# First norm's factor by a diagonal product, weights loaded first, gates and keys behind the first block

### What does this kernel compute?

```python
h = x
xn = rmsnorm(h, norm_mix_g)                      # (h * r) * g, r = rsqrt(mean(h*h) + eps)
proj = xn @ w_in                                 # 2048 x 7176
bc, cc, uc, q, k, v, o, gates = split(proj)
y_conv = bc * causal_conv3(cc * uc, conv_w)
gates = gates + mlstm_gate_b                     # the last 8 columns of proj
hm = rmsnorm(mlstm_chunkwise(q, k, v, gates), mlstm_norm_g)
h = h + concat(y_conv, sigmoid(o) * hm) @ w_out
h = h + peer(rmsnorm(h, norm_ffn_g), peer_wq, peer_keys, peer_u, peer_v)
h = h + sigmoid(rmsnorm(h, norm_ple_g) @ ple_w_gate) * (p @ ple_w_proj)
out = rmsnorm(h, norm_final_g)
```

### What was edited?

VectorE forms xn = h * g for the first norm; the factor 1/root is multiplied into the identity, and TensorE's product of xn with that diagonal matrix takes the place of the transposition. The squares go to unused rows, since xn is written at the same time. SyncE issues the first four weight quarters right behind x and the gain; the gate weights go out on ScalarE's queue, the other small loads behind the weights. The products for the taps, p, gates and keys stand between block 0 and block 1, in banks 4 to 7, and block 0 stands outside the loop. Raw keys and p lie in other buffers, and ScalarE rounds block 1's first two quarters before it waits for the gates.

```diff
--- before.py
+++ after.py
@@ -136,8 +136,7 @@
         state = big[:, 0:2 * H * HW].rearrange("p (h d e) -> p h d e", h=H, d=2)
         num = big[:, 2 * H * HW:4 * H * HW].rearrange("p (a h e) -> p a h e", a=TT, h=H)
 
-        keys_raw = qT.rearrange("p c t -> p (c t)").rearrange("p (a c) -> p a c", c=P)
-        p_raw = big[:, CT * S:CT * S + TT * PLE].rearrange("p (a c) -> p a c", a=TT)
+        keys_raw = zT.rearrange("p c t -> p (c t)").rearrange("p (a c) -> p a c", c=P)
 
         u_rows = [big[:, i * D:(i + 1) * D] for i in range(G)]
         v_rows = [big[:, (G + i) * D:(G + i + 1) * D] for i in range(G)]
@@ -152,6 +151,8 @@
         ple_rows = scores1[:, 0:D // NK, :].rearrange("p a n -> p (a n)")
         tmp = sb("tmp", [P, 1024])
 
+        p_raw = scores0[:, 0, :, :].rearrange("p h s -> p (h s)").rearrange("p (a c) -> p a c", a=TT)
+        unread = [a.rearrange("p c t -> p (c t)") for a in (qT, kT)]
         pw = scores0[:, :, :, :].rearrange("p a h s -> p (a h) s")
         diag_e = scores1[:, 0:TT * H, :]
         scT = diag_e
@@ -171,6 +172,7 @@
         cols = sb("cols", [P, TAPS, CT])
         gw = tmp[:, 256:256 + KT * 2 * H].rearrange("p (k n) -> p k n", k=KT)
         gw_split = sb("gw_split", [P, KT, 2, 2 * H], F32R)
+        rstd_diag = tmp[:, 512:512 + TT * P].rearrange("p (t n) -> p t n", t=TT)
         gT = tmp[0:4 * H, 0:S]
         gb = sb("gb", [P, 2 * H])
         eps = sb("eps", [P, 1])
@@ -237,6 +239,7 @@
         sum_ready = sem("sum_ready")
         sq_done = sem("sq_done")
         xn_ready = sem("xn_ready")
+        rstd_ready = sem("rstd_ready")
         tr_mm = sem("tr_mm")
         xT_a = sem("xT_a")
         xT_v = sem("xT_v")
@@ -315,26 +318,25 @@
             sp.dma_start(h[:, 0, :], x[0:P, :]).then_inc(x_in[0], 16)
             sp.dma_start(g_rows, g_mix.to_broadcast([P, D])).then_inc(gain_in[0], 16)
             sp.dma_start(h[:, 1, :], x[P:2 * P, :]).then_inc(x_in[1], 16)
-            sp.dma_start(gw, w_in[:, GATES_AT:GATES_AT + 2 * H].rearrange("(k p) n -> p k n", p=P))\
-                .then_inc(small_in[0], 16)
+            def load(slot, n, src, quarter, col):
+
+                sp.wait_ge(lo_ready, n * HALVES + HALVES)
+                sp.sem_inc(passed_s, 1)
+                sp.dma_start(raw[slot], src.rearrange("(k p) n -> p k n", p=P)
+                             [:, quarter * KQ:(quarter + 1) * KQ, bass.ds(col, NB)]).then_inc(raw_in[slot], 16)
+
+            def stream(src, at, blocks, block0, order=ORDER_IN):
+                with sp.Fori(0, blocks) as i:
+                    for j, quarter in enumerate(order):
+                        load(j, i * RING + (block0 * RING + j), src, quarter, i * NB + at)
+
+            for j in range(RING):
+                load(j, j, w_in, j, Q_AT)
             sp.dma_start(gb[:, :], gate_b.to_broadcast([P, 2 * H])).then_inc(small_in[1], 16)
             sp.dma_start(stack, conv_w.rearrange("j (c p) -> (j c) p", p=P)).then_inc(small_in[2], 16)
             sp.dma_start(p_raw, p.rearrange("(a t) c -> t a c", t=P)).then_inc(small_in[4], 16)
             sp.dma_start(keys_raw, keys.rearrange("a n c -> n a c")).then_inc(small_in[5], 16)
-
-            def load(slot, n, src, quarter, col):
-
-                sp.wait_ge(lo_ready, n * HALVES + HALVES)
-                sp.sem_inc(passed_s, 1)
-                sp.dma_start(raw[slot], src.rearrange("(k p) n -> p k n", p=P)
-                             [:, quarter * KQ:(quarter + 1) * KQ, bass.ds(col, NB)]).then_inc(raw_in[slot], 16)
-
-            def stream(src, at, blocks, block0, order=ORDER_IN):
-                with sp.Fori(0, blocks) as i:
-                    for j, quarter in enumerate(order):
-                        load(j, i * RING + (block0 * RING + j), src, quarter, i * NB + at)
-
-            stream(w_in, Q_AT, 8, 0)
+            stream(w_in, Q_AT + NB, 7, 1)
             stream(w_in, B_AT, 6, 8)
             stream(w_out, 0, BLOCKS_OUT, OUT0, ORDER_OUT)
             sp.wait_ge(conv_v, 2)
@@ -454,13 +456,18 @@
             def transpose_norm(norm, tiles=(0, 1)):
 
                 for t in tiles:
+                    if norm == 0:
+                        pe.wait_ge(rstd_ready, t + 1)
                     for q in range(4):
                         if q % 2 == 0:
                             pe.wait_ge(xn_ready, (norm * TT + t) * 2 + q // 2 + 1)
                         s = 4 * t + q
                         for j in range(4):
-                            last = nc.tensor.transpose(ps[s][:, j * P:(j + 1) * P],
-                                                       xn[:, t, (4 * q + j) * P:(4 * q + j + 1) * P], ident[:, :])
+                            to, part = ps[s][:, j * P:(j + 1) * P], xn[:, t, (4 * q + j) * P:(4 * q + j + 1) * P]
+                            if norm == 0:
+                                last = nc.tensor.matmul(to, part, rstd_diag[:, t, :], start=True, stop=True)
+                            else:
+                                last = nc.tensor.transpose(to, part, ident[:, :])
                         last.then_inc(tr_mm, 1)
 
             def wait_half(i, block0, half):
@@ -513,16 +520,17 @@
                     last.then_inc(half_used, 1)
 
             transpose_norm(0)
-            pe.wait_ge(xT_v, 4)
+            pe.wait_ge(xT_v, 8)
+            channel_block(0, 0, 0)
 
             pe.wait_ge(small_in[2], 16)
             rows = TAPS * CT
-            nc.tensor.transpose(ps[1][:, 0:rows], stack, ident[0:rows, 0:rows]).then_inc(setup_mm, 1)
+            nc.tensor.transpose(ps[5][:, 0:rows], stack, ident[0:rows, 0:rows]).then_inc(setup_mm, 1)
 
             pe.wait_ge(small_in[4], 16)
             for t in range(TT):
                 for k in range(PT):
-                    last = nc.tensor.transpose(ps[2][:, k * S + t * P:k * S + (t + 1) * P],
+                    last = nc.tensor.transpose(ps[6][:, k * S + t * P:k * S + (t + 1) * P],
                                                p_raw[:, t, k * P:(k + 1) * P], ident[:, :])
             last.then_inc(setup_mm, 1)
 
@@ -533,9 +541,8 @@
                 last.then_inc(setup_mm, 1)
 
             pe.wait_ge(small_in[5], 16)
-            transpose_keys(0, 3)
-
-            pe.wait_ge(xT_v, 8)
+            transpose_keys(0, 7)
+
             pe.wait_ge(gw_v, 1)
             for k in range(KT):
                 both = gw_split[:, k, :, :].rearrange("p z n -> p (z n)")
@@ -543,6 +550,7 @@
                 last = nc.tensor.matmul(ps[4][0:4 * H, 0:S], both, xT_hi[:, k, :], start=False, stop=(k == KT - 1))
             last.then_inc(gT_mm, 1)
             for n in range(1, 4):
+                pe.wait_ge(setup_v, n)
                 transpose_keys(n, 4 + n)
 
             pe.wait_ge(gT_v, 1)
@@ -551,8 +559,8 @@
                                            ident[0:4 * H, 0:4 * H])
             last.then_inc(gates_mm, 1)
 
-            pe.wait_ge(setup_v, 3)
-            with pe.Fori(0, 2) as i:
+            channel_block(1, 0, 1)
+            with pe.Fori(1, 2) as i:
                 for b in range(2):
                     pe.wait_ge(free_v, i * 4 + (2 * b + 2))
                     channel_block(b, i * 2, b)
@@ -745,7 +753,7 @@
 
             def square(t):
 
-                step.done(nc.scalar.activation(xn[:, t, :], h[:, t, :], ACT.Square, accum_out=sq_sum[:, t:t + 1]))
+                step.done(nc.scalar.activation(unread[t], h[:, t, :], ACT.Square, accum_out=sq_sum[:, t:t + 1]))
                 step.wait()
 
             def square_part(t, n):
@@ -794,20 +802,22 @@
                 act.wait_ge(x_in[t], 16)
                 square(t)
                 mean_root(t, 0)
+            act.dma_start(gw, w_in[:, GATES_AT:GATES_AT + 2 * H].rearrange("(k p) n -> p k n", p=P))\
+                .then_inc(small_in[0], 16)
             act.dma_start(o_gain, g_mlstm.to_broadcast([P, CONV])).then_inc(small_in[3], 16)
+            transposes_hi(0)
+            hi_quarters(0, 2)
             act.wait_ge(small_in[0], 16)
             nc.scalar.activation(gw_split[:, :, 0, :], gw, ACT.Copy).then_inc(gw_a, 1)
-            transposes_hi(0)
-            hi_quarters(0, 2)
-
+            hi_quarters(2, RING + 2)
 
             act.wait_ge(abs_ready, 1)
             step.done(nc.scalar.activation(exp_f[:, :, :], abs_f[:, :, :], ACT.Exp, scale=-1.0))
             step.wait()
             nc.scalar.activation(log_f[:, :, :], exp_f[:, :, :], ACT.Ln, bias=1.0).then_inc(softplus, 1)
 
-            hi_quarters(2, RING)
-            hi_blocks(1, 6)
+            hi_quarters(RING + 2, 2 * RING)
+            hi_blocks(2, 6)
             hi_quarters(6 * RING, 6 * RING + 2)
 
 
@@ -1005,17 +1015,29 @@
                     else:
                         v.tensor_scalar(to, ps[2 * b + j][:, :], scale, None, ALU.mult).then_inc(free_v, 1)
 
-            normalise(0)
+            for t in range(TT):
+                dve.wait_ge(x_in[t], 16)
+                if t == 0:
+                    dve.wait_ge(gain_in[0], 16)
```

(25 more changed lines are left out.)

### What does the profiler show before the change?

One profiled execution on the slowest core, in us unless ns is written; L12 is line 12 of the kernel. 1 busy time (PEld: TensorE's weight loads), 2 busy tenths in 40 slices (PEclk: granted clock), 3 DMA queues, 4 the chain that ended last, 5 costly groups with the idle time before them and its releaser, 6 DMA issues.

```text
span 1983.1 us, 17550 instructions
## 1 busy us (share of the span) xinstructions
PE 1607.1 (81%) x6223; PEld 965.6 (49%) x6223; DVE 968.5 (49%) x1520; ACT 341.2 (17%) x495; POOL 1054.3 (53%) x734
## 2 busy tenths in 40 slices
PE   7999999898987777777777777877777777776698
PEld 6988899787972222222322232332332222222276
DVE  3011410802566666666666566655555545555512
ACT  4334533344430000000000000110000000000144
POOL 5878688786776334343433443445633344334285
PEclk9999999998999999999999999999999999999899
DMA  8545355454569999999999999999999999999852
GB/s 272 185 155 191 128 191 172 168 193 140 177 236 392 421 422 421 422 421 422 421 422 420 419 422 422 422 421 422 399 422 422 421 422 422 422 422 421 318 199 85
DMA packets 133595, 659.05 MB, mean 332 GB/s; under 512 B 12300, under 2 KB 12580, under 8 KB 66980
## 3 DMA queue, kind: packets, MB, share of 16 engines
q0 software_dynamic: 73728, 536.90, 65.5%
q1 hardware_dynamic: 59668, 120.94, 18.1%
q10 hardware_dynamic: 144, 0.52, 0.1%
HBM read 656.23 MB, written 2.10 MB: 332 GB/s over the span
## 4 chain that ended last, share of the span: by engine, by line
DMA 43%; PE 40%; DVE 7%; issue 6%; POOL 2%; ACT 1%; SPq 1%; DVEq 0%; POOLq 0%; ACTq 0%
DMA big<-in_peer_u,expert 37%; PE ps L688 9%; DMA big<-in_peer_v,expert 6%; PE ps L479 5%; PE ps L483 5%; PE ps L481 5%; DVE big L1308 4%; PE ps L492 4%; PE ps L494 4%; PE ps L496 4%; POOL big L408 1%; PE ps L720 1%; DVE big L1163 0%; DMA big<-in_peer_keys 0%; DVE xn L986 0%
## 5 line engine op out<-in xcount | busy, mean ns | idle before, releaser
L1308 DVE CUSTOM_DVE_ANT_0 big<-big,xn 128x2048 f32<-128x2048 f32 x256 | 606.6, 2370 | 508.1 <-DMA big<-in_peer_u,expert 508.0
L408 POOL DMA_INDIRECT big<-in_peer_v,expert x256 | 277.7, 1085 | 637.7 <-PE ps L688 610.8
L688 PE MATMUL ps<-big,mix_consts 128*128 128x512 f32 x1000 | 469.8, 613 | 159.1 <-DVE ones L1319 67.9
L688 PEld LDWEIGHTS ps<-big,mix_consts 128*128 128x128 f32 x1000 | 182.6, 192 | 442.4 <-issue 203.2
L397 POOL DMA_INDIRECT big<-in_peer_u,expert x256 | 275.4, 1076 | 91.2 <-issue 86.4
L388 POOL TENSOR_TENSOR w_lo<-big,w_hi 128x1024 fp32r<-128x1024 f32 x104 | 250.5, 2416 | 117.1 <-ACT w_hi L780 117.0
L688 PE MATMUL ps<-big,mask 128*128 128x512 f32 x500 | 237.8, 619 | 87.4 <-DVE mix_consts L1319 60.3
L688 PE MATMUL ps<-big,ones 128*128 128x512 f32 x500 | 236.2, 616 | 80.0 <-DVE mask L1319 66.7
L388 POOL TENSOR_TENSOR w_lo<-raw,w_hi 128x1024 fp32r<-128x1024 f32 x104 | 249.1, 2403 | 65.4 <-ACT w_hi L780 65.3
L479 PE MATMUL ps<-xT_hi,w_lo 128*128 128x256 f32 x896 | 254.9, 284 | 3.0 <-DVE xT_lo L994 2.2
L483 PE MATMUL ps<-xT_hi,w_hi 128*128 128x256 f32 x896 | 254.3, 284 | 0.0
(11 more groups left out here) (190 smaller groups left out, 1016.0 us busy)
## 6 DMA issues: line engine op xcount, KB each, us to landing
raw<-in_w_in SPq DMA_DIRECT2D x28, 1024.0 KB, 5.1
big<-in_w_in SPq DMA_DIRECT2D x28, 1024.0 KB, 5.1
raw<-in_w_out SPq DMA_DIRECT2D x8, 1024.0 KB, 5.1
big<-in_w_out SPq DMA_DIRECT2D x8, 1024.0 KB, 5.1
raw<-in_peer_wq SPq DMA_DIRECT2D x8, 1024.0 KB, 5.1
big<-in_peer_wq SPq DMA_DIRECT2D x8, 1024.0 KB, 5.1
raw<-in_ple_w_gate SPq DMA_DIRECT2D x8, 1024.0 KB, 9.2
big<-in_ple_w_gate SPq DMA_DIRECT2D x8, 1024.0 KB, 5.1
```

What stands on the lines that cost most here:

```text
L408: pool.indirect_dma_start(out=v_rows[k % G], out_offset=None, in_=v_tab[:, :], in_offset=bass.IndirectOffsetOnAxis(ap=expert[:, k:k + 1], ...
L688: last_mm = nc.tensor.matmul(ps[4 * t + n][:, :], v_diag[s], v_rows[s][:, n * NB:(n + 1) * NB], start=False, stop=True, skip_group_check=True)
L1308: v.tensor_tensor_reduce(out=u_rows[k % G], in0=u_rows[k % G], in1=xn[:, k // SLOTS, :], scale=1.0, scalar=0.0, op0=ALU.mult, op1=ALU.add, ...
```

### How long did it take before?

| | |
|---|---|
| median of 3 runs | 1984.15 us (1983.8 to 1984.63) |
| the profiled execution's own time | 1984.83 us |
| its span in the profile | 1983.1 us |
| TensorE busy | 1607.1 us (81%) |
| VectorE busy | 968.5 us (49%) |
| ScalarE busy | 341.2 us (17%) |
| GpSimd busy | 1054.3 us (53%) |
| first product of block 0 | 28.10 us after the span's start |

### What happened to the run time?

About level: a run takes 0.38% more time than it did.

| | before | after |
|---|---|---|
| median | 1984.62 us (6 runs) | 1992.31 us (6 runs, 1990.97 to 1993.74) |
| ratio | | 1.0038, 95% interval 1.0025 to 1.0051 |
| the profiled execution's own time | 1984.83 us | 1991.66 us |
| its span | 1983.1 us | 1989.9 us |
| first product of block 0 | 28.10 us | 26.45 us |

The account below looks back on a forecast made before the run. The prediction took the moment from which TensorE can run blocks back to back as the bound. Earlier block 0, slow clock and exposed keys and gates summed to -6.3 + 1.7 + 6.0 = +1.4 us, giving 1985.6 us, range 1982.0 to 1993.0.

Parts of the forecast that it names:

- likeliest case: Whole kernel: 1985.6 us, within 0.2% of before; chances: same 0.60, slower 0.32, faster 0.08.
- What bounds the stage: From the first channel block on, TensorE is busy without a gap (22.00 of 22.00 us); a shifted start moves the end equally.
- The weights were in time: Before block 0: weights stand right behind the inputs and arrive in time, so ScalarE's evictions are the next limit.
- Keys and gates, exposed: Between block 0 and block 1: 7.1 us less 1.7 of slow clock, plus about 0.6 for small transposes, 6.0 us.
- The slow clock: In block 0, after TensorE was idle: about 3.4 us at the lower clock level, a loss of 1.7 us.
- The start of block 0: ScalarE's evictions run from near 14 to 18.3 us, so block 0 starts near 21.8, 6.3 us earlier.
- the strongest way to a slower time: ScalarE's queue: the load behind the gate weights' load blocks for 7.63 us, delaying evictions and block 0; about 1993 us.
- the step that took the diagonal product for a transposition of the same shape: First norm on TensorE: the diagonal product replaces a transposition of the same shape and saves little, since ScalarE comes behind.
- The sum: Over the start through block 1: earlier block 0, slow clock, exposed keys and gates, -6.3 + 1.7 + 6.0 = +1.4 us.
- The upper bound: Top of the range, 1993.0 us; the case of a load issue blocked on ScalarE's queue gave about 1993 us.

### Why was the prediction right in its range and wrong in its likeliest case?

The prediction gave 1985.6 us as the likeliest time, within 0.2% of before, with a range of 1982.0 to 1993.0. The kernel took 1992.31 us against 1984.62, a ratio of 1.0038 (1.0025 to 1.0051).

**The main cause.** The transpositions of taps, p and keys and the gates were moved from a wait that they mostly filled to a place where nothing hides them. Before, they ran on TensorE while the first weights were loaded and split, and held block 0 for 0.9 us at most (the first split half was there at about 27.2, a quarter of GpSimd's 9.47 us after 24.81, and block 0 started at 28.10); behind block 0 they take 6.4 us (51.56 to 57.93) between two blocks that would run back to back. With this move alone, put into the kernel before, the ratio was 1.0036 (1.0023 to 1.0050). The other parts were to pay for it with an earlier block 0, and brought 1.65 us (28.10 to 26.45).

**What bounds the stage: right.** The prediction said that a shift of the first blocks moves the end by as much. Block 1 ended 6.78 us later and the span grew by 6.8. The weights were in time, as it said: ScalarE went on to them without a wait.

**Keys and gates, exposed: right.** 6.0 us were set down, 6.4 measured.

**The slow clock: right.** 1.7 us were set down. TensorE had idled for 5.09 us, the granted clock was 0.50 (1.2 GHz) in the next 4.4 us, and block 0 took 2.0 us longer than before. In the kernel before the clock was at 0.50 from 20.9 to 23.7 us, over the first keys and gates, while block 0 still waited for its weights.

**The start of block 0: the step that failed.** It was to come at 21.8, 6.3 us earlier than before, because ScalarE's evictions of the transposed input were to start near 14 us. They started at 18.91 and block 0 at 26.45, so the term was -1.65 us. Two things stood in the way, and either alone would have kept block 0 late: with one of them gone it started at 25.55 or 26.67.

The first was the load right behind the gate weights' load on ScalarE's queue. Its issue held ScalarE for 5.70 us. The prediction named this as the strongest way to a slower time, from the 7.63 us that the gate bias's load, behind the same gate weights, took on SyncE, but did not make it the likeliest case. With the two loads swapped, both issues took 0.46 us or less and the first eviction started at 13.72. The Trainium skill, "DMA: Bandwidth & Descriptors", section "Issuing engines are not separate DMA queues", puts the time on the sequencer to start a transfer as usually small beside the transfer. That agrees with the 0.40 and 0.46 us of the swapped pair, which landed 6.4 and 15.4 us after their issue; the held issue took 5.70 of 15.2 us, which is not small beside it, and here the measurement decides.

The second was the step that took the diagonal product for a transposition of the same shape that costs no more. In float32 it is not: 32 pieces made 64 records of TensorE and took 10.28 us without a pause, to 21.36, where the 32 transpositions before took 3.65 and 2.29 us, to 17.15. Part of either ran at a slower pace; at the same pace a product took about twice as long as a transposition: 0.43 against 0.22 us a piece early on, 0.24 against 0.11 later. The gain in VectorE's work, which let TensorE have the second tile's factor at 13.6, was lost on this. With the loads swapped alone, ScalarE waited for TensorE until 21.43 and block 0 started at 25.55; with plain transpositions alone it started at 26.67; with both at 21.26, near the 21.8 of the forecast. The Trainium skill, "TensorE: Matmul & The Clock Gate", section "Terms", states that the transposition mode is 4 times as fast for float32. The trace agrees in direction, with a factor of about two at either pace, and here the measurement decides.

**The sum.** Forecast: -6.3 + 1.7 + 6.0 = +1.4 us. Measured: -1.65 + 2.0 + 6.4 = +6.75 us. With both obstacles out of the way the kernel measured 1.0005 (0.9996 to 1.0014) of the kernel before, close to the forecast's 1.0007 (1985.6 / 1984.15). Of the 5.35 us between the two sums, 4.65 lie in the start of block 0; the other two terms were short by 0.3 and 0.4 us.

That the time still lies inside the range is partly luck. The upper bound came from the held issue alone, set down at 7.63 us where 5.70 were measured, and plain transpositions with the held issue did give 1.0035 (1.0023 to 1.0048). But with the issue not held, the diagonal products alone left 1.0024 (1.0015 to 1.0033), which the prediction had no term for: its likeliest case would have missed even so.

What stays open: why a load behind the gate weights is held was not tried further. The gate weights came as 2048 pieces of 32 bytes (2048 rows of 8 float32), and the runs show that a load behind them is held and that ahead of them it is not. Small pieces are not the only thing that does it: in the kernel after, the issues of the third and fourth weight quarters on SyncE took 3.07 and 3.20 us, with only loads of 1 MB ahead of them. What the rest of the change is worth with keys and gates left ahead of block 0 was not run.

### What carries over to other kernels?

Work that fills the wait for the first operands is nearly free where it stands; moving it behind the first block pays only if the block then starts earlier by more than that work, plus what the idle engine's slower clock costs. Before pricing an earlier start, look at every instruction of each engine in the new order, the issues of loads too: a load behind one of many small pieces can hold the engine that issues it. A float32 product with an identity-like matrix isn't priced by the transposition that it replaces; here it took about twice as long.

### What did the runs show of the hardware?

The issue of a load that stands right behind the gate weights' load took 7.63 us on SyncE and 5.70 and 5.79 us on ScalarE; the gate weights' own issue took 0.45 us there, and with theirs the last of the two both issues took 0.46 us or less. Behind large loads an issue can be held too, as for the third and fourth weight quarters in the kernel after:

```profile
3.61 6.38 SPq L325 DMA_DIRECT2D big<-in_w_in  x2
```

On ScalarE the profile shows the hold only in the queue's lines; the wait that follows is put down to TensorE or to "issue".

A float32 product of 128 by 128 with 128 columns appears as two records of TensorE, a transposition as one (the tile's rows, duration in ns min/median/max, of the kernels before and after):

```profile
L462 PE MATMUL ps<-ident,xn x32: 272/376/446, 9.8 to 16.9; 128*128 128x128 f32 x32
```

```profile
L468 PE MATMUL ps<-tmp,xn x64: 274/276/551, 11.1 to 21.1; 128*128 128x128 f32 x64
```

Each of the two has a slower and a faster stretch, and the granted clock reads 1.00 in both. The records of the products, a slower and a faster microsecond:

```profile
L468 PE MATMUL ps<-tmp,xn x7: 421/422/422, 11.6 to 12.9; 128*128 128x128 f32 x7
```

```profile
L468 PE MATMUL ps<-tmp,xn x12: 275/276/276, 18.7 to 20.0; 128*128 128x128 f32 x12
```

and of the transpositions:

```profile
L462 PE MATMUL ps<-ident,xn x6: 421/421/421, 10.2 to 11.3; 128*128 128x128 f32 x6
```

```profile
L462 PE MATMUL ps<-ident,xn x8: 272/272/331, 14.9 to 15.7; 128*128 128x128 f32 x8
```

From the first to the last start that is about 0.22 us a record in the slower stretches and 0.12 and 0.11 in the faster ones. A record costs the same in both kernels; the product needs two of them. What sets the pace is not shown.
